# Query and key units of two attention layers: high and low activations side by side in one moving operand, two PSUM banks a unit

## The chip, the cores and the metric

One core of a Trainium2 chip runs the kernel. The metric is the device time of one execution in microseconds (us). TensorE (PE) multiplies, VectorE (DVE) and ScalarE (ACT) do the elementwise work, GpSimd and SyncE issue transfers. TensorE's weight loads (PEld) overlap its matmuls. Its results land in PSUM, which has eight banks of 128 partitions x 512 fp32.

## The reference

Four transformer layers work on 256 tokens of width 1024. Layers 0 and 1 are of another kind and are not touched. Layers 2 and 3 ("memory layers") are:

```python
xn = rms_norm_2(h, norm_mix[i])
mkv = rms_norm_2(mem, norm_mem[i]) @ w_mem_kv[i]      # keys, values of the memory: mk, mv
proj = xn @ w_in                                      # q, k, v of 12 heads (768 wide each), qm of 4 heads (256)
...                                                   # layer 2 only: f_logit, 12 columns
self_out = fox_attention(q, k, v, log_f)              # layer 3: moba_attention(q, k, v, slopes)
mem_out = memory_attention(qm, mk, mv)
h = h + concat(self_out, mem_out) @ w_out[i]
h = h + (silu(gate) * up) @ w_down[i]                 # of rms_norm_2(h, norm_ffn[i]) @ w_gate_up[i]
```

Everything is fp32. The kernel gets fp32 precision from three products of rounded parts: with W = W_high + W_low and x = x_high + x_low it computes W_high x_high + W_high x_low + W_low x_high.

## The kernel before

**Streams.** All weights pass through a ring of three slots (`RING` = 3) in one fixed order, 1 MB (a *unit*, 256 output columns) at a time: SyncE loads `raw`, ScalarE copies it rounded into `whigh` (`high`, L1105), VectorE subtracts (`low`, L1552) into `wlow`, TensorE multiplies. A slot's `whigh` can be overwritten when TensorE is through with the unit three earlier. `high(u)` and `low(u)` stand at fixed places of the ScalarE and VectorE programs, which are in order, as TensorE's is.

**The units of a memory layer.** They follow each other as `mk` (still in the layer before), `mv`, `qm`, in layer 2 also `f` (108 columns, `unit_rows`), then the steps s = 0 to 8: q0 k0 v0 q1 k1 v1 q2 k2 v2, then four units of `w_out` (s = 9 to 12) and the feed-forward part `ffn`. A q, k or qm unit has the weights stationary and gives, for each of two halves j of 128 output columns, a block [128, 256 tokens]. `unit_columns` computes both halves into the two halves of one bank, with 3 x 8 matmuls of 256 columns a half (`split3`, L388 to L390). The first half behind a norm (that of `qm`) is computed by `high_first` in another order, so that it can begin before all of `xn_low` is there.

**Attention between the units.** Between and inside the steps stand, for eight pairs of heads j (`PAIRS_OF_HEADS`; j = 0, 1 are the memory heads, which need `qm` and `mk`): `pair_logits(j)` behind step BEGIN[j] (L631), `pair_turned(j)` behind the step after (L653, transposes of the probabilities, which needs `prob_ready` from VectorE), `pair_values(j)` in the middle of the step after that (L667, which needs ScalarE's copies `f_pT`). BEGIN = (0, 1, 2, 3, 5, 6, 8, 9).

**Taking the results.** `spread_rstd(n)` on TensorE (L511) spreads the norm's factor over the partitions in bank 7, and ScalarE copies it into the tile `spread` (L1135). VectorE's `scaled` reads a unit's bank once, 512 columns, and multiplies by `spread` (L1594; with the factor 0.125 for queries L1596), which also frees the bank. `v` units are scaled and taken by ScalarE (`take_rows`, L1150). In layer 2, behind unit f, VectorE also computes a chain on 108 rows (L2079 to L2084), ScalarE takes its Exp and Ln (L1486, L1487, with table loads), and VectorE scans and splits it (L2128, L1611 to L1616). That chain stands in VectorE's queue ahead of the first probabilities (L2137, L2140).

**Banks.** `bank4()` takes the next of banks 0, 1, 6, 7 in turn; logits and values use 2 to 5. A unit waits (`fill`) until its bank's last user has released it. `spread_rstd` always uses bank 7.

**The wide form exists already** in `ffn`'s `up`: `xn` holds `xn_high` and `xn_low` side by side, so 8 matmuls of 512 columns (L544) give W_high x_high in the left half of a bank and W_high x_low in the right, and 8 of 256 (L547) add W_low x_high to the left. ScalarE copies the right half into `up_half` (L1173), VectorE adds the left (L1669) and multiplies by `spread` (L1674).

Of the kernel before, what the change touches and what calls it, by code (L numbers as in the profile page):

```python
# [112 lines left out]
def build(nc, A, out, scratch):  # L113
# [99 lines left out]
    f_bias = at("f_bias", [P, 1])  # L213
    mem, memT = at("mem", [P, TT, D]), at("memT", [P, KT, T])
    mem_spread = at("mem_spread", [P, T])
    end2 = place[0]
    row_gain = at("row_gain", [P, D], offset=ground + 6 * UNIT)
    up_half = at("up_half", [P, 4, T], offset=ground + 8 * UNIT)
# [8 lines left out]
    def copied(w):  # L227
# [29 lines left out]
    lb_max, lb_exp, lb_ready, key_ready, lng_ready, diff_ready, lexp_ready, level_ready = (  # L257
        sem(n) for n in ("lb_max", "lb_exp", "lb_ready", "key_ready", "lng_ready", "diff_ready", "lexp_ready", "level_ready"))
    att_clear, o_sq, o_sum, o_root, gate_silu = (sem(n) for n in ("att_clear", "o_sq", "o_sum", "o_root", "gate_silu"))
    f_parts, f_expd, rows_ready = sem("f_parts"), sem("f_expd"), sem("rows_ready")  # L260
    act_step, dve_step = sem("act_step"), sem("dve_step")
    out_stored, final_ready = sem("out_stored"), [sem(f"final_ready{n}") for n in range(4)]
# [9 lines left out]
    ab, cw, fox, moba = A["ab_w_in"][0], A["c_w_in"][0], A["w_in_fox_2"][0], A["w_in_moba_2"][0]  # L272
    STREAM, FIRST = [], {}
    OUT_TILES = {0: (4, 6, 0, 2), 1: (0, 2, 4, 6), 2: (6, 0, 2, 4), 3: (6, 0, 2, 4)}
    OUT_BANKS = {0: (0, 1, 6, 7), 1: (0, 1, 2, 3), 2: (0, 1, 6, 7), 3: (0, 1, 6, 7)}
    TURN_BANK = {0: 2, 1: 4, 2: 2, 3: 2}

    AB_UNITS = [("ikiw", 0)] + [(n[:-1], int(n[-1])) for n in
# [91 lines left out]
    def _(pe):  # L370
# [11 lines left out]
        def emptied(name):  # L382

            f = FILLS[name]
            pe.wait_ge(bank_empty[f.bank], f.now)
# [32 lines left out]
        def unit_columns(u, name, bank, ah, al, between=None):  # L418

            f, o = fill(name, bank)  # L420
            fetched(u)
            wh, wl = w_views(u, 256)
            for j in range(2):
                if j and between is not None:
                    between()
                if j == 0 and ah is xn_high and fresh[0] is not None:
                    high_first(o[:, 0:T], wh, wl)
                    continue
                for k in range(KT):
                    last = split3(o[:, j * T:(j + 1) * T], wh[:, k, j * P:(j + 1) * P],  # L430
                                  wl[:, k, j * P:(j + 1) * P], ah[:, k, :], al[:, k, :], k == 0, k == KT - 1)
            last.then_inc(bank_full[bank], 1)
            USED[u] = (bank_full[bank], f.now, 0)

        def unit_rows(u, name, bank):

# [502 lines left out]
        for l in (2, 3):  # L939
            pe.wait_ge(mem_ready, 1)  # L940
            f, o = fill(("mem_spread", l), 4)
            for t in range(TT):
                last = pe.matmul(o[:, t * P:(t + 1) * P], mem_rstd[:, t:t + 1].broadcast_to([P, P]), ident,
                                 start=True, stop=True)
            last.then_inc(bank_full[4], 1)
            unit_tokens(FIRST["mem", l] + 1, ("mv", l), bank4(), y_high, y_low)
            unit_columns(FIRST["qm", l], ("qm", l), bank4(), xn_high, xn_low)
            spread_rstd(5 + 3 * (l - 2))
            if l == 2:
                unit_rows(FIRST["f", l], ("f", l), bank4())  # L950

            accs = []
            for s in range(13):
                name, n = "qkv"[s % 3], s // 3

                def values():

                    for j, (kind, p) in enumerate(PAIRS_OF_HEADS):
                        if s == BEGIN[j] + 2:
                            emptied(("mv", l) if kind == "memory" else ("v", l, p // 2))  # L960
                            pair_values(l, j, f_mv if kind == "memory" else f_v)

                if s >= 9:
                    out_unit(l, s - 9, 6 + 3 * (l - 2), accs, values)
                elif name == "v":
                    unit_tokens(FIRST["v", l, n], ("v", l, n), bank4(), xn_high, xn_low, between=values)
                else:
                    unit_columns(FIRST[name, l, n], (name, l, n), bank4(), xn_high, xn_low, between=values)
                for j in range(8):
                    if s == BEGIN[j] + 1:  # L970
                        pair_turned(l, j)
                for j, (kind, p) in enumerate(PAIRS_OF_HEADS):
                    if s == BEGIN[j] and kind == "memory":
                        emptied(("mk", l))
                        emptied(("qm", l))
                        pair_logits(l, j, f_qm, f_mk)
                    elif s == BEGIN[j]:
                        if p == 0 and l == 2:
                            pe.wait_ge(rows_ready, 1)
                        emptied(("q", l, p // 2))  # L980
                        emptied(("k", l, p // 2))
                        pair_logits(l, j, f_q, f_k)
            ffn(l, 6 + 3 * (l - 2), 8 if l == 2 else None)

# [95 lines left out]
    def _(act):  # L1080
# [56 lines left out]
        def norm(n, done, gain, u):  # L1137

            norm_turned(n, xn_high, gain)
            act.wait_ge(x_done, done)  # L1140
            norm_rms(x, rms_ready)
            high(u)
            spread_rstd(n)

        def take_rows(u, name, dst, n=256, func=ACT.Copy):

# [300 lines left out]
        for l in (2, 3):  # L1447
# [11 lines left out]
            else:  # L1459
# [4 lines left out]
                norm_turned(8, xn_high, MIX2 + KT, (2, 3))  # L1464
                memory_taken(l)
            spread_rstd(5 + 3 * (l - 2))
            high(FIRST["qm", l] + RING)
            if l == 2:
                high(FIRST["f", l] + RING)
            h0 = A_HEADS + 16 * (l - 2)  # L1470
            for s in range(13):
# [5 lines left out]
                if s >= 9:  # L1477
                    if s < 12:
                        high(FIRST["out", l] + s - 9 + RING)
                elif name == "v":  # L1480
                    take_rows(FIRST["v", l, n], ("v", l, n), f_v[:, :, 256 * n:256 * (n + 1)])
                else:
                    high(FIRST[name, l, n] + RING)
                if s == 0 and l == 2:
                    act.wait_ge(f_parts, 1)
# [45 lines left out]
    def _(dve):  # L1531
# [56 lines left out]
        def scaled(name, dst, scale=None):  # L1588

            o, empty = full(name)  # L1590
            o3 = o[:, :].rearrange("p (j t) -> p j t", j=2)
            r = spread[:, :].unsqueeze(1).broadcast_to([P, 2, T])
            if scale is None:
                dve.tensor_tensor(dst, o3, r, ALU.mult).then_inc(empty, 1)  # L1594
            else:
                dve.scalar_tensor_tensor(dst, o3, scale, r, ALU.mult, ALU.mult).then_inc(empty, 1)  # L1596

        def norm_low(n, dst_high, dst_low, gain, parts=range(4)):
            for q in parts:
# [463 lines left out]
        for l in (2, 3):  # L2063
# [8 lines left out]
                              mem_spread[:, :].unsqueeze(1).broadcast_to([P, 2, T]), ALU.mult).then_inc(empty, 1)  # L2072
            low(FIRST["mem", l] + 1 + RING)
            emptied(("rstd", 5 + 3 * (l - 2)))
            take(FIRST["qm", l], ("qm", l), f_qm[:, :, :], 0.125)
            if l == 2:
                low(FIRST["f", l] + RING)
                o, empty = full(("f", l))
# [8 lines left out]
            for s in range(13):  # L2087
# [6 lines left out]
                        dve.tensor_tensor(y_low[:, k, :], psum[f.bank][:, 0:T], y_high[:, k, :].bitcast(F),  # L2094
                                          ALU.subtract).then_inc(bank_empty[f.bank], 1)
                if s < 9 and name == "q":
                    scaled(("q", l, n), f_q[:, 2 * n:2 * n + 2, :], 0.125)
                elif s < 9 and name == "k":
                    scaled(("k", l, n), f_k[:, 2 * n:2 * n + 2, :])
                for j, (kind, p) in enumerate(PAIRS_OF_HEADS):  # L2100
                    if s == BEGIN[j]:
                        cut = [slice(t * T, (t + 1) * T) if kind == "memory" else slice(0, P) if t == 0 else
# [106 lines left out]
```

## Time and profile before

| | |
|---|---|
| three timed runs | 1314.68, 1313.66, 1314.66 us; median 1314.66 |
| the profiled execution | 1311.25 us, of which the span from first to last instruction is 1309.4 |
| PE busy | 1279.9 us (98%) |
| DVE busy | 985.7 us (75%) |
| ACT busy | 742.9 us (57%) |
| chain that ended last | PE 86%, DVE 7%, ACT 4%, DMA 2%, issue 1% |
| granted TensorE clock | 0.997 mean |

Layer 2 takes its first unit at about 693 us and its feed-forward part begins at about 815; in layer 3 these are 1006 and 1119. Times in rows are from the start of the span. In rows of the timeline the number in front is the start, the second is the duration, "x8" is a merged run of eight instructions, and the bracket says how long the engine was idle before and who released it. Successive matmuls overlap (a row of 0.28 us may be followed by the next after 0.12 us), so their pace is read from starts. A row of the windows view has the stretch, its length, the busy time (and number of instructions) of PE, PEld, DVE, ACT and POOL, the granted TensorE clock as a share of 2.4 GHz, the busy share of the DMA engines, and GB/s.

### The profile page before, as it was taken

The page shows a single profiled execution, that of the slowest core. Times are in us where ns is not written, and L with a number is a line of the kernel's source. Part 1 is how long each engine was busy: PE and PEld are TensorE (multiplying, and loading weights), DVE is VectorE, ACT ScalarE, POOL GpSimd, SP SyncE. Part 2 cuts the span into 40 slices and gives each one's busy share as a digit, 9 for nine tenths or more (in the row PEclk, how much of TensorE's full clock was granted, in tenths as well). Part 3 has the DMA queues.
Part 4 walks back from the last instruction along what each step waited for, and adds up shares of the span by engine and source line. Part 5 has one row for each costly group of instructions (what it writes and reads, how often), then busy time and mean ns, then how long its engine had stood idle before and what let it go on. Part 6 is the DMA issues. An engine that isn't in the chain of part 4 may idle for free.

```text
span 1309.4 us, 21438 instructions
## 1 busy us (share of the span) xinstructions
PE 1279.9 (98%) x8154; PEld 1134.8 (87%) x8154; DVE 985.7 (75%) x1441; ACT 742.9 (57%) x1089; POOL 17.8 (1%) x34
## 2 busy tenths in 40 slices
PE   8999999999999999999999999999999999999998
PEld 7898888888899988788889787888889997888886
DVE  5785698888778777998887766866666665766665
ACT  5464565555778556755556555644446555644443
POOL 2000000000000001000000000000000000000000
PEclk9999999999999999999999999999999999999999
DMA  9553365555444347465546343655554544555551
GB/s 319 192 161 130 131 213 198 187 188 184 147 136 129 101 156 244 161 208 190 188 153 193 110 149 97 209 187 187 189 192 156 165 138 148 181 189 187 187 187 55
DMA packets 168919, 223.27 MB, mean 171 GB/s; under 512 B 5240, under 2 KB 150784, under 8 KB 168720
## 3 DMA queue, kind: packets, MB, share of 16 engines
q1 hardware_dynamic: 166480, 216.11, 50.2%
q0 software_dynamic: 1936, 5.54, 1.3%
q8 instruction: 49, 0.80, 0.3%
q10 hardware_dynamic: 432, 0.64, 0.1%
q14 instruction: 22, 0.18, 0.0%
HBM read 221.21 MB, written 1.06 MB: 170 GB/s over the span
## 4 chain that ended last, share of the span: by engine, by line
PE 86%; DVE 7%; ACT 4%; DMA 2%; issue 1%; DVEq 0%; ACTq 0%
PE bank L544 21%; PE bank L388 15%; PE bank L389 15%; PE bank L390 15%; PE bank L547 11%; DVE wlow L1552 2%; PE bank L872 2%; ACT whigh L1105 2%; PE bank L631 1%; PE bank L667 1%; PE bank L653 1%; DMA raw<-in_ffn_w_down 1%; PE bank L465 1%; ACT xs L1128 1%; DMA raw<-in_w_in_fox 0%
## 5 line engine op out<-in xcount | busy, mean ns | idle before, releaser
L1552 DVE TENSOR_TENSOR wlow<-raw,whigh 128x2048 fp32r<-128x2048 f32 (+1 forms) x203 | 462.3, 2280 | 145.0 <-ACT whigh L1105 144.5
L1105 ACT ACTIVATE whigh<-raw 128x2048 fp32r<-128x2048 f32 x202 | 385.7, 1912 | 262.9 <-PE bank L390 166.9
L544 PE MATMUL bank<-xn,whigh 128*128 128x512 f32 x1312 | 328.0, 392 | 1.8 <-DVE up_a L1669 1.8
L544 PEld LDWEIGHTS bank<-xn,whigh 128*128 128x128 f32 x1312 | 238.1, 189 | 46.3 <-DVE wlow L1552 2.2
L547 PEld LDWEIGHTS bank<-xn,wlow 128*128 128x128 f32 x1312 | 179.0, 190 | 12.8
L547 PE MATMUL bank<-xn,wlow 128*128 128x256 f32 x1312 | 182.9, 282 | 0.0
L388 PE MATMUL bank<-xn,whigh 128*128 128x256 f32 (+1 forms) x560 | 161.7, 289 | 0.3 <-ACT spread L1135 0.3
L389 PE MATMUL bank<-xn,whigh 128*128 128x256 f32 (+1 forms) x560 | 158.3, 283 | 0.0
L390 PE MATMUL bank<-xn,wlow 128*128 128x256 f32 (+1 forms) x560 | 158.2, 283 | 0.0
L388 PE MATMUL bank<-whigh,g_high 128*128 128x512 f32 x354 | 138.6, 391 | 4.5 <-DVE g_low L1705 3.7
L389 PE MATMUL bank<-wlow,g_high 128*128 128x512 f32 x354 | 137.8, 389 | 0.0
L390 PE MATMUL bank<-whigh,g_low 128*128 128x512 f32 x354 | 137.3, 388 | 0.0
L1173 ACT ACTIVATE up_half<-bank 128x256 f32<-128x256 f32 x168 | 57.7, 376 | 98.4 <-PE bank L547 98.3
L388 PEld LDWEIGHTS bank<-xn,whigh 128*128 128x128 f32 (+1 forms) x560 | 106.9, 191 | 7.1 <-issue 6.4
L389 PEld LDWEIGHTS bank<-xn,whigh 128*128 128x128 f32 (+1 forms) x560 | 107.1, 191 | 0.0
L390 PEld LDWEIGHTS bank<-xn,wlow 128*128 128x128 f32 (+1 forms) x560 | 107.0, 191 | 0.0
L388 PE MATMUL bank<-whigh,xn 128*128 128x256 f32 (+1 forms) x304 | 89.1, 293 | 2.9 <-DVE wlow L1552 2.9
L389 PE MATMUL bank<-wlow,xn 128*128 128x256 f32 (+1 forms) x304 | 86.5, 285 | 0.0
L390 PE MATMUL bank<-whigh,xn 128*128 128x256 f32 (+1 forms) x304 | 86.4, 284 | 0.0
L388 PEld LDWEIGHTS bank<-whigh,g_high 128*128 128x128 f32 x354 | 66.6, 188 | 18.2 <-DVE g_low L1705 3.5
L390 PEld LDWEIGHTS bank<-whigh,g_low 128*128 128x128 f32 x354 | 66.5, 188 | 14.1
L389 PEld LDWEIGHTS bank<-wlow,g_high 128*128 128x128 f32 x354 | 66.6, 188 | 12.0
(291 smaller groups left out, 1761.5 us busy)
## 6 DMA issues: line engine op xcount, KB each, us to landing
raw<-in_ffn_w_up SPq DMA_DIRECT2D x44, 1024.0 KB, 5.1
raw<-in_w_gate_up SPq DMA_DIRECT2D x44, 1024.0 KB, 5.1
raw<-in_ffn_w_down SPq DMA_DIRECT2D x22, 1024.0 KB, 4.9
raw<-in_w_down SPq DMA_DIRECT2D x22, 1024.0 KB, 4.9
raw<-in_c_w_in SPq DMA_DIRECT2D x16, 1024.0 KB, 5.5
raw<-in_ab_w_in SPq DMA_DIRECT2D x14, 1024.0 KB, 7.1
raw<-in_w_in_fox SPq DMA_DIRECT2D x10, 1024.0 KB, 5.4
raw<-in_w_in_moba SPq DMA_DIRECT2D x10, 1024.0 KB, 5.1
```

The costliest lines, as they stand in the source:

```text
L388: pe.matmul(o, lh, rh, start=start, stop=False)
L389: pe.matmul(o, lh, rl, start=False, stop=False)
L390: return pe.matmul(o, ll, rh, start=False, stop=stop)
L465: last = pe.transpose(o[:, kk * T + t * P:kk * T + (t + 1) * P], src[:, t, (2 * q + kk) * P:(2 * q + kk + 1) * P], ident)
L544: pe.matmul(o[:, :].rearrange("p (h t) -> p h t", h=2), wh[:, k, j * P:(j + 1) * P], xn[:, :, k, :], start=k == 0, stop=False)
L547: last = pe.matmul(o[:, 0:T], wl[:, k, j * P:(j + 1) * P], xn_high[:, k, :], start=False, stop=k == KT - 1)
L631: last = pe.matmul(o[e][:, c], q[r, p, t * P:(t + 1) * P], k[r, p, 0:n], start=whole or t == 0, stop=whole or (l == 3 and t == 1))
L653: last = pe.transpose(o[:, to:to + P], f_p[2 * (j % 2) + e][:, of:of + P], ident)
L872: last = pe.matmul(o[:, c * 64:(c + 1) * 64], h_k[:, h, own] if n == 7 else ec, ec.rearrange("p (b s m) -> p b s m", s=2, m=LEVELS[n])[:, ...
L1105: act.activation(whigh[s][:, 0:w], raw[s][:, 0:w], ACT.Copy).then_inc(w_high, 1)
L1173: act.activation(up_half[:, 2 * part + j, :], psum[f.bank][:, T:2 * T], ACT.Copy).then_inc(half_ready, 1)
L1552: dve.tensor_tensor(wlow[s][:, 0:w], raw[s][:, 0:w], whigh[s][:, 0:w].bitcast(F), ALU.subtract).then_inc(w_low, 1)
```

## The change

`unit_columns` gives way to `unit_wide` for `qm`, all q and all k units of layers 2 and 3 (14 units). A half is now computed as in `up`, into a bank of its own: two banks a unit. ScalarE's new `wide_half` copies the right half of each bank into `f_half` (two sets, taken in turn; it waits until the unit before last has been scaled). VectorE's `scaled_wide` adds left half and copy for each j, which releases the bank, and multiplies the sum by `spread` in SBUF. `pair_logits` now waits for the counter `unit_scaled`. `mk`, `mv`, `v`, `f` and the first half of `qm` keep their matmuls (that half is 16 into the left and 8 into the right). Two rows of `OUT_BANKS` follow from the new turn of the banks.

```diff
-    OUT_BANKS = {0: (0, 1, 6, 7), 1: (0, 1, 2, 3), 2: (0, 1, 6, 7), 3: (0, 1, 6, 7)}
+    OUT_BANKS = {0: (0, 1, 6, 7), 1: (0, 1, 2, 3), 2: (0, 1, 7, 6), 3: (6, 7, 0, 1)}
...
+        def unit_wide(u, name, banks, between=None):
+
+            fetched(u)
+            wh, wl = w_views(u, 256)
+            for j in range(2):
+                if j and between is not None:
+                    between()
+                f, o = fill(name + (j,), banks[j])
+                if fresh[0] is not None:
+                    high_parts(o, wh, wl).then_inc(bank_full[f.bank], 1)
+                    continue
+                for k in range(KT):
+                    pe.matmul(o[:, :].rearrange("p (h t) -> p h t", h=2), wh[:, k, j * P:(j + 1) * P], xn[:, :, k, :],
+                              start=k == 0, stop=False)
+                for k in range(KT):
+                    last = pe.matmul(o[:, 0:T], wl[:, k, j * P:(j + 1) * P], xn_high[:, k, :], start=False, stop=k == KT - 1)
+                last.then_inc(bank_full[f.bank], 1)
+            USED[u] = (bank_full[f.bank], f.now, 0)
...
-            unit_columns(FIRST["qm", l], ("qm", l), bank4(), xn_high, xn_low)
+            unit_wide(FIRST["qm", l], ("qm", l), (bank4(), bank4()))
...
-                    unit_columns(FIRST[name, l, n], (name, l, n), bank4(), xn_high, xn_low, between=values)
+                    unit_wide(FIRST[name, l, n], (name, l, n), (bank4(), bank4()), between=values)
...
-                        emptied(("q", l, p // 2))
-                        emptied(("k", l, p // 2))
+                        pe.wait_ge(unit_scaled, 7 * (l - 2) + 2 * (p // 2) + 3)
...
+        def wide_half(count, name):
+
+            if count >= 2:
+                act.wait_ge(unit_scaled, count - 1)
+            for j in range(2):
+                o, _ = full(name + (j,))
+                act.activation(f_half[:, count % 2, j, :], o[:, T:2 * T], ACT.Copy).then_inc(half_taken, 1)
...
             spread_rstd(5 + 3 * (l - 2))
+            wide_half(7 * (l - 2), ("qm", l))
             high(FIRST["qm", l] + RING)
...
                 else:
+                    wide_half(7 * (l - 2) + 2 * n + (2 if name == "k" else 1), (name, l, n))
                     high(FIRST[name, l, n] + RING)
...
+        def scaled_wide(count, name, dst, scale):
+
+            for j in range(2):
+                dve.wait_ge(half_taken, 2 * count + j + 1)
+                f = FILLS[name + (j,)]
+                dve.tensor_tensor(dst[:, j, :], psum[f.bank][:, 0:T], f_half[:, count % 2, j, :], ALU.add).then_inc(bank_empty[f.bank], 1)
+            for j in range(2):
+                emptied(name + (j,))
+            r = spread[:, :].unsqueeze(1).broadcast_to([P, 2, T])
+            if scale is None:
+                dve.tensor_tensor(dst, dst, r, ALU.mult).then_inc(unit_scaled, 1)
+            else:
+                dve.scalar_tensor_tensor(dst, dst, scale, r, ALU.mult, ALU.mult).then_inc(unit_scaled, 1)
```

TensorE at the start of layer 2, before: the end of `qm` (bank 1), the spread of the norm's factor (bank 7), the beginning of unit `f`.

```order
L390 MATMUL bank1<-xn_60,wlow2_57 128x256
L511 MATMUL bank7<-const_68,rstd_75 128x128 [waits bank_empty7,rstd_ready]
L511 MATMUL bank7<-const_68,rstd_75 128x128
L388 MATMUL bank6<-xn_60,whigh0_52 108x256 [waits w_low,bank_empty6]
L389 MATMUL bank6<-xn_60,whigh0_52 108x256
```

The same place after the change (L532 is the spread, L390 begins unit `f`).

```order
L449 MATMUL bank6<-xn_60,whigh2_54 128x512 [waits bank_empty6]
L449 MATMUL bank6<-xn_60,whigh2_54 128x512 x7
L452 MATMUL bank6<-xn_60,wlow2_57 128x256 x8
L532 MATMUL bank7<-const_68,rstd_75 128x128 [waits bank_empty7,rstd_ready]
L532 MATMUL bank7<-const_68,rstd_75 128x128
L390 MATMUL bank7<-xn_60,whigh0_52 108x256 [waits w_low,bank_empty7]
```

`qm` takes banks 1 and 6 now, so the turn brings unit `f` to bank 7, right behind the spread that is in bank 7 as well. In layer 3, which has no `f`, q0 stands there:

```order
L532 MATMUL bank7<-const_68,rstd_75 128x128 [waits bank_empty7,rstd_ready]
L532 MATMUL bank7<-const_68,rstd_75 128x128
L449 MATMUL bank7<-xn_60,whigh2_54 128x512 [waits bank_empty7,w_low]
L449 MATMUL bank7<-xn_60,whigh2_54 128x512 x7
L452 MATMUL bank7<-xn_60,wlow2_57 128x256 x8
L449 MATMUL bank0<-xn_60,whigh2_54 128x512 [waits bank_empty0]
```

Before the change q0 of layer 3 was in bank 6.

VectorE behind unit `f` of layer 2, before: the end of the chain on 108 rows, q0 scaled, the maxima of the first logits, the weights of q1, the scan.

```order
L2084 TENSOR_SCALAR xs_59<-xs_59 108x256
L1596 SCALAR_TENSOR_TENSOR f_q_149<-bank7,spread_79 128x512 [waits bank_full7,dve_step]
L2120 TENSOR_REDUCE negmax_81<-bank2 128x1 [waits bank_full2]
L2120 TENSOR_REDUCE negmax_81<-bank2 128x1
L2120 TENSOR_REDUCE negmax_81<-bank3 128x1 [waits bank_full3]
L2120 TENSOR_REDUCE negmax_81<-bank3 128x1
L1552 TENSOR_TENSOR wlow1_56<-raw1_50,whigh1_53 128x2048 [waits w_high]
L2128 SCALAR_TENSOR_TENSOR xs_59<-xs_59 108x256 [waits f_expd]
```

And after the change:

```order
L2129 TENSOR_SCALAR xs_59<-xs_59 108x256
L1633 TENSOR_TENSOR f_q_149<-bank0,f_half_169 128x256 [waits half_taken,dve_step]
L1633 TENSOR_TENSOR f_q_149<-bank1,f_half_169 128x256 [waits half_taken]
L1640 SCALAR_TENSOR_TENSOR f_q_149<-f_q_149,spread_79 128x512 [waits bank_empty1,bank_empty0]
L2165 TENSOR_REDUCE negmax_81<-bank2 128x1 [waits bank_full2]
```

One instruction has become three, ahead of all that follows.

## Rows read from the trace of the kernel before

**Rows 1.** Busy time of the engines in two stretches, layers 2 and 3 without `ffn`.
```profile
690.00:840.00 150.00, 144.81 (x1050) 128.84 (x1049) 103.95 (x182) 91.37 (x168) 0.00 (x0) 0.99 0.47 151
...
1000.00:1125.00 125.00, 122.64 (x926) 109.86 (x926) 81.01 (x147) 72.93 (x142) 0.55 (x1) 1.00 0.42 139
```

**Rows 2.** Timeline of PE: a narrow half (qm's second, layer 3), then two wide halves.
```profile
1015.16 0.28 PE L388 MATMUL bank<-xn,whigh 128*128 128x256 f32 x1
...
1018.04 0.60 PE L511 MATMUL bank<-const,rstd 128*128 128x128 f32 x4
...
862.79 2.00 PE L544 MATMUL bank<-xn,whigh 128*128 128x512 f32 x8
...
865.59 2.00 PE L544 MATMUL bank<-xn,whigh 128*128 128x512 f32 x8
```

**Rows 3.** Timeline, layer 2: unit f begins; ScalarE copies the spread.
```profile
705.70 0.36 PE L388 MATMUL bank<-xn,whigh 128*108 128x256 f32 x1
...
706.59 0.39 ACT L1135 ACTIVATE spread<-bank 128x256 f32<-128x256 f32 x1
```

**Rows 4.** Timeline, layer 3: q0 begins; ScalarE copies the spread.
```profile
1018.40 0.36 PE L388 MATMUL bank<-xn,whigh 128*128 128x256 f32 x1
...
1018.68 0.39 ACT L1135 ACTIVATE spread<-bank 128x256 f32<-128x256 f32 x1 [3.50 <-PE bank L511]
```

**Rows 5.** Timeline, layer 2, s = 9: v2 is taken; the first `w_out` unit begins.
```profile
785.06 0.82 ACT L1150 ACTIVATE f_v<-bank,rstd 128x256 f32<-128x256 f32 x2
...
786.20 0.47 PE L388 MATMUL bank<-whigh,y_high 128*128 128x512 f32 x1 [2.03 <-issue]
```

**Rows 6.** Timelines of PE, DVE and ACT, layer 2, q0's end to the first transposes.
```profile
714.47 1.13 PE L631 MATMUL bank<-f_mk,f_qm 64*128 64x256 f32 x8
...
724.42 1.94 PE L653 MATMUL bank<-const,f_p 128*128 128x128 f32 x8 [2.87 <-DVE f_p L2140]
...
712.98 2.29 DVE L1552 TENSOR_TENSOR wlow<-raw,whigh 128x2048 fp32r<-128x2048 f32 x1 [1.87 <-ACT whigh L1105]
...
716.82 0.69 DVE L1596 SCALAR_TENSOR_TENSOR f_q<-bank,spread 128x512 f32<-128x512 f32 x1
...
720.95 0.68 DVE L2128 TENSOR_TENSOR_SCAN xs<-xs 108x256 f32<-108x256 f32 x1
...
714.63 1.91 ACT L1105 ACTIVATE whigh<-raw 128x2048 fp32r<-128x2048 f32 x1 [1.69 <-PE bank L390]
...
719.59 0.42 ACT L1487 ACTIVATE xs<-xs 108x256 f32<-108x256 f32 x1
```

**Rows 7.** Windows of layer 2: behind the wait for the probabilities; over that at s = 9.
```profile
724.42:728.00 3.58, 3.58 (x17) 2.74 (x17) 1.18 (x3) 2.32 (x3) 0.00 (x0) 0.56 0.38 127
...
783.00:786.30 3.30, 1.27 (x13) 0.75 (x12) 2.10 (x7) 3.05 (x6) 0.00 (x0) 1.00 0.47 162
```

**Rows 8.** Timelines of ACT and DVE in `ffn` of layer 2: a half copied, added, multiplied.
```profile
871.37 0.38 ACT L1173 ACTIVATE up_half<-bank 128x256 f32<-128x256 f32 x1 [2.41 <-PE bank L547]
...
871.34 0.88 DVE L1669 TENSOR_TENSOR up_b<-bank,up_half 128x256 f32<-128x256 f32 x2
872.32 0.69 DVE L1674 TENSOR_TENSOR up_b<-up_b,spread 128x512 f32<-128x512 f32 x1
```

**Rows 9.** Timeline of DVE, layer 2, s = 3: q1 scaled; logits of pair 3 masked.
```profile
744.26 0.69 DVE L1596 SCALAR_TENSOR_TENSOR f_q<-bank,spread 128x512 f32<-128x512 f32 x1 [1.24 <-PE bank L390]
745.93 1.02 DVE L2108 TENSOR_TENSOR f_p<-bank,const 128x384 f32<-128x384 f32 x2 [0.97 <-PE bank L639]
```

**Rows 10.** Timelines, layer 2, s = 4 to 5: ScalarE copies transposed probabilities; TensorE uses them.
```profile
754.75 0.85 ACT L1493 ACTIVATE f_pT<-bank 128x384 f32<-128x384 f32 x2
...
756.27 0.87 PE L667 MATMUL bank<-f_pT,f_v 128*64 128x256 f32 x8
```

**Rows 11.** Timelines, layer 3: the last probabilities of pair 0; their transposes.
```profile
1030.17 0.62 DVE L2140 TENSOR_SCALAR f_p<-f_p,expinv 128x256 f32<-128x256 f32 x2
...
1031.25 1.04 PE L653 MATMUL bank<-const,f_p 128*128 128x128 f32 x8
```

More of the change, by code:

```diff
@@ L215, in build @@
     mem_spread = at("mem_spread", [P, T])
+    f_half = at("f_half", [P, 2, 2, T])
     end2 = place[0]
@@ L259, in build @@
     att_clear, o_sq, o_sum, o_root, gate_silu = (sem(n) for n in ("att_clear", "o_sq", "o_sum", "o_root", "gate_silu"))
+    half_taken, unit_scaled = sem("half_taken"), sem("unit_scaled")
     f_parts, f_expd, rows_ready = sem("f_parts"), sem("f_expd"), sem("rows_ready")
@@ L974, in _ @@
                         emptied(("mk", l))
-                        emptied(("qm", l))
+                        pe.wait_ge(unit_scaled, 7 * (l - 2) + 1)
                         pair_logits(l, j, f_qm, f_mk)
@@ L2074, in _ @@
             emptied(("rstd", 5 + 3 * (l - 2)))
-            take(FIRST["qm", l], ("qm", l), f_qm[:, :, :], 0.125)
+            scaled_wide(7 * (l - 2), ("qm", l), f_qm[:, :, :], 0.125)
+            low(FIRST["qm", l] + RING)
             if l == 2:
@@ L2096, in _ @@
                 if s < 9 and name == "q":
-                    scaled(("q", l, n), f_q[:, 2 * n:2 * n + 2, :], 0.125)
+                    scaled_wide(7 * (l - 2) + 2 * n + 1, ("q", l, n), f_q[:, 2 * n:2 * n + 2, :], 0.125)
                 elif s < 9 and name == "k":
-                    scaled(("k", l, n), f_k[:, 2 * n:2 * n + 2, :])
+                    scaled_wide(7 * (l - 2) + 2 * n + 2, ("k", l, n), f_k[:, 2 * n:2 * n + 2, :], None)
                 for j, (kind, p) in enumerate(PAIRS_OF_HEADS):
```

## The prediction

> **What bounds the kernel now.** I read the page's shares first: PE is busy for 98% of the span and 86% of the chain that ended last, so time moves only if TensorE's program gets shorter or its idle time changes. The windows view then says how much idle time the touched stretches hold [rows 1]: 150.00 - 144.81 = 5.19 us in layer 2 and 125.00 - 122.64 = 2.36 us in layer 3, with DVE busy for 69% and 65% of them and ACT for 61% and 58%. So TensorE sets the end, but the two others are full enough that work put ahead of something TensorE waits for can show. The timeline says where the 5.19 us are: 2.87 us before the first transposes of layer 2, which wait for VectorE's probabilities [rows 6], and 2.03 us before the first `w_out` unit, which waits for v2 to be taken out of its bank [rows 5]; what is left is a few tenths in the norm. A third view, granted clock by stretch, shows a price that idle time alone does not: after the 2.87 us of waiting the clock is 0.56 on average for 3.58 us, after the 2.03 us it stays at 1.00 [rows 7]. 0.56 is a mix of the two levels 1.2 and 2.4 GHz, with 0.88 of the stretch at the lower: 0.88 x 3.58 = 3.15 us, half of which, 1.6 us, is lost.
>
> **The matmuls.** A narrow half is 24 matmuls and takes 1018.04 - 1015.16 = 2.88 us, 120 ns each. A wide half, 8 of 512 columns and 8 of 256, takes 865.59 - 862.79 = 2.80 us [rows 2]. `ffn` has the same `xn`, the same shapes and also two engines reading PSUM beside it, so I take its pace without correction. The gain is 0.08 us a half. 14 units have 28 halves; the first half of `qm` is computed as before in both layers, so 26 change: 26 x 0.08 = 2.1 us, of which layer 2 and layer 3 have 13 halves each. This is the whole gross gain, and it is only 0.16% of the time. Bounds: 2 x 120 = 240 ns of narrow pace give way to some 230 ns of wide, and the starts are given to 0.01 us, so 0.07 to 0.09 a half, 1.8 to 2.3 us.
>
> The Trainium skill, page "TensorE: Matmul & The Clock Gate", section "Back-to-back issue gap", gives a pace of N/2.4 + 2.5 ns, by which the two forms differ by only the fixed part of eight matmuls: an estimate of 0.02 us a half and 0.5 us in all. The trace disagrees (0.08 us a half), and I go by the trace.
>
> **What the new turn of the banks adds.** This is the first place where TensorE loses. Layer 2: unit f is now in bank 7, behind the spread, which ScalarE has to copy out first. Before, f started at 705.70 and ScalarE's copy ran from 706.59 to 706.98 [rows 3]. Nothing in ScalarE's queue up to that copy is changed. From the end of a ScalarE read to the TensorE instruction that needed the bank, the trace shows 786.20 - (785.06 + 0.82) = 0.3 us [rows 5]. So f starts at 707.3, 1.6 us later than before. Layer 3: q0 is in bank 7 there. The copy is released by TensorE's spread, which comes 0.08 earlier (one wide half), so it ends at 1018.68 + 0.39 - 0.08 = 1018.99, and q0 starts at 1019.3 in place of 1018.40 [rows 4], 0.9 us later. Queued behind these on TensorE is everything. Bounds: a faster handoff of 0.2 takes off 0.1 each; no reason allows less, as the copy and its place are unchanged.
>
> **Layer 2 up to the probabilities.** The 1.6 us do not count in full, since TensorE has 2.87 us to wait later on; what counts is when the probabilities come. q0 ended at 714.47 [rows 6] and now ends at 714.47 + 1.6 - 0.16 = 715.9. Two engines lead from there to the probabilities.
> - VectorE: the weights of v0 start at 712.98 after 1.87 us of idle time, released by ScalarE, and that hides the added work for `qm`. The chain on 108 rows is unchanged and q0's scaling comes at 716.82. It was one instruction of 0.69 us. It becomes two adds and a product, which in `ffn` run from 871.34 to 872.32 + 0.69 = 873.01, 1.67 us [rows 8]: 0.98 us more. q0's last half is there by then (715.9 + 0.2 + 0.4). The scan moves from 720.95 to 721.9.
> - ScalarE: the weights of q1 started at 714.63. They move by q0's 1.44 us and by one copy of up to 0.38, to 716.4, 1.8 us. The Exp and Ln behind them, with their table loads, end at 719.59 + 0.42 + 1.8 = 721.8, just before the scan wants them at 721.9. Their slack of 0.9 us is used up.
> So the probabilities come 0.9 to 1.0 us later; I take 0.95. TensorE, which was ready at 721.55, is ready at 721.55 + 1.6 - 0.32 = 722.8 and waits until 725.4: 2.6 us in place of 2.87.
>
> **Behind that.** Four wide units are left in layer 2, 8 x 0.08 = 0.64 us gained, and in layer 3 twelve halves behind the wait, 0.96 us. Is a new wait hidden there? In s = 3 VectorE's scaling was released at 744.26 and the next logits were ready at 745.93, 1.67 us later [rows 9]. The new form needs, from the same release, the copy, its add and the product: 871.37 to 873.01 = 1.64 us [rows 8]. It just fits; without that cover it would cost its 0.98 us a unit. ScalarE's queue shifts by at most 0.38 us a unit. The nearest use is that of the transposed probabilities: copied by 755.60, used at 756.27 [rows 10], so 0.67 us become 0.3. In layer 3 the last probabilities of pair 0 were ready at 1030.79 [rows 11]. They shift by 0.74 with q0's end (0.9 - 0.16) and by up to 0.5 of VectorE's longer scaling, part of whose 0.98 fell into idle time before: 1032.0. Their transposes are the second four of a run that started at 1031.25 and now starts at 1031.25 + 0.9 - 0.32 = 1031.8, so the second four are due at 1032.3. Hidden, by 0.3. The wait of 2.03 us for v2 stays: v is taken as before, and all four banks are waited for ahead of the first matmul in whatever order `OUT_BANKS` has them.
>
> **Sum.** Layer 2: + 0.95 - 0.64 = + 0.3. Layer 3: + 0.9 - 0.96 = - 0.06. Together + 0.25 us against the profiled execution's 1311.25. The timed runs lie 3.4 us above that one, which I take to be no matter of the kernel, so 1314.66 + 0.25 = 1314.9.
>
> **The rivals.**
> - *The low clock does not come* (A). The idle time that brought it shrinks from 2.87 to 2.6 us, and 2.03 us did not bring it [rows 7]. Then layer 2 gains 1.6 us: - 1.35, 1313.3. For it speaks that 2.6 lies between, and that the three times, 1.0 us apart, would allow that it comes in some executions only; against, that 2.6 is nearer the one that did. 0.18. The Trainium skill, page "TensorE: Matmul & The Clock Gate", section "What's actually happening", says that the clock is judged on a rhythm of its own that does not restart with a kernel, by which the same idle time could bring the low level in one execution and not in the next; no row here shows that.
> - *The gain comes in full* (B): the delays at bank 7 are taken up, in layer 2 because the probabilities keep their time, in layer 3 because ScalarE's copy comes sooner. - 2.1 us, 1312.6; with A - 3.7, 1311.0, the only way to clearly faster. Against it stand the copy's row and the unchanged queue ahead of it. 0.10, with A 0.04 of these.
> - *The new waits cost the clock* (C, the slower side). TensorE now idles at bank 7, 1.6 us in layer 2 and about 1 us in layer 3, where it never did. If such a gap brings the lower level for 3.15 us, each costs 1.6 us: + 0.25 + 3.2 = + 3.4, 1318.1, or + 1.9 for one. It decides if 1.6 us of idle time is enough; the 2.03 us with a clock of 1.00 speak against. 0.12, half of it for both.
> - *Covers that just fit do not* (D): the places with 0.1 to 0.3 us left each lose a few tenths, in eight units + 1 to + 2.5, 1316.5. 0.12.
> - *As summed*, 0.48.
>
> **How the numbers follow.** A measurement of this kernel can tell 0.2%, 2.6 us, from no change. Faster by more needs A with B (0.04) or something that I have not seen, for instance another placement of the clock's changes elsewhere in the program: 0.11. Slower by more needs C twice, the upper end of D, or the unseen: 0.13. The rest, 0.76, is within it. The sum's own range is 1314.0 to 1315.9 (pace 0.3 either way, probabilities 0.5, handoffs 0.2). The range reaches over A, half of B and most of D, and to the single case of C: 1312.4 to 1317.2.
>
> **What would show it.** Wide halves at 2.80 us each; f of layer 2 behind 1.5 us of idle time and q0 of layer 3 behind about 0.9, both released by the copy of `spread`; the first transposes of layer 2 about 1 us later against the start of the layer, with 2.6 us of idle time, and the stretch behind them at a clock near 0.56; no new wait of TensorE between there and `w_out`. The prediction is wrong if the halves take 2.88 or 2.60 us, if the clock stays at 1.00 behind the transposes or falls behind bank 7, or if logits or values wait in the steps of s = 1 to 8.

## The result and the profile after

| | before | changed |
|---|---|---|
| timed runs | 1313.66 us (1310.85 to 1314.75, 7 runs) | 1317.74 us (1316.78 to 1318.53, 7 runs) |
| ratio, changed to before | | 1.0032, 95% interval 1.0021 to 1.0044 |
| the profiled execution | 1311.25 us, clock 0.997 | 1317.35 us, clock 0.994 |

The change costs 0.32%, some 4 us. The forecast was + 0.25 us. The time lies outside the stated range of 1312.4 to 1317.2 us. The traces are 6.1 us apart instead of 4, because the profiled execution of the kernel before was 2.4 us under its median and that of the changed kernel 0.4 us.

The page of the changed kernel: TensorE has 208 instructions fewer, and its span is 6.1 us longer.

```profile
span 1315.5 us, 21093 instructions
PE 1283.4 (98%) x7946; PEld 1126.3 (86%) x7946; DVE 996.7 (76%) x1469; ACT 751.1 (57%) x1117; POOL 17.8 (1%) x34
```

Who kept TensorE waiting in layer 2 of the changed kernel (us in total, times, longest):

```profile
PE bank L449 <- DVE f_mk L2115: 3.0, 1, 3.0
PE bank L674 <- DVE f_p L2185: 2.7, 2, 2.3
PE bank L390 <- issue: 2.0, 1, 2.0
PE bank L390 <- ACT spread L1155: 0.5, 1, 0.5
PE bank L486 <- DVE x L1684: 0.3, 1, 0.3
```

The first row is a wait that neither kernel before nor forecast has: the wide matmuls L449 wait for VectorE's `f_mk`, the taking of the unit `mk`. TensorE's timeline shows whose matmuls they are, second half of `qm`, first four rows, and what follows:

```profile
701.48 1.12 PE L547 MATMUL bank<-xn,whigh 128*128 128x256 f32 x8
705.63 3.19 PE L449 MATMUL bank<-xn,whigh 128*128 128x512 f32 x8 [3.03 <-DVE f_mk L2115]
708.61 1.63 PE L452 MATMUL bank<-xn,wlow 128*128 128x256 f32 x8
710.08 0.60 PE L532 MATMUL bank<-const,rstd 128*128 128x128 f32 x4
711.16 0.37 PE L390 MATMUL bank<-xn,whigh 128*108 128x256 f32 x1 [0.47 <-ACT spread L1155]
...
729.01 0.63 PE L674 MATMUL bank<-const,f_p 128*128 128x128 f32 x4 [2.34 <-DVE f_p L2185]
730.02 0.88 PE L674 MATMUL bank<-const,f_p 128*128 128x128 f32 x4 [0.38 <-DVE f_p L2185]
...
790.81 0.47 PE L390 MATMUL bank<-whigh,y_high 128*128 128x512 f32 x1 [2.03 <-issue]
...
820.81 0.63 PE L486 MATMUL bank<-const,x 128*128 128x128 f32 x4 [0.28 <-DVE x L1684]
```

`mk` lies in bank 6, where the layer before computed it. In the kernel before, VectorE took it just as late, and nobody minded, since the next user of bank 6 was unit f at 705.70 [rows 3]; `qm`'s second half ran in bank 1 from 702.47. Timelines of DVE and PE before, in layer 2, and of DVE in layer 3:

```profile
704.91 0.69 DVE L2071 TENSOR_TENSOR f_mk<-bank,mem_spread 128x512 f32<-128x512 f32 x1
...
702.47 0.28 PE L388 MATMUL bank<-xn,whigh 128*128 128x256 f32 x1
...
1012.78 0.68 DVE L2071 TENSOR_TENSOR f_mk<-bank,mem_spread 128x512 f32<-128x512 f32 x1
```

Now that half is in bank 6 and waits until 705.63. VectorE takes `mk` when it did before (timeline of DVE, changed kernel), and the half begins as soon as that has ended:

```profile
704.89 0.68 DVE L2115 TENSOR_TENSOR f_mk<-bank,mem_spread 128x512 f32<-128x512 f32 x1
```

In layer 3 of the kernel before the taking ends at 1013.46, ahead of the half's start at 1015.16 [rows 2], and the changed kernel has no such wait there. Windows of the changed kernel (columns as before, the clock is the third from the end):

```profile
702.44:705.63 3.19, 0.16 (x3) 0.00 (x1) 1.99 (x4) 3.16 (x6) 0.00 (x0) 1.00 0.02 6
705.63:709.50 3.87, 3.87 (x13) 3.23 (x14) 2.29 (x1) 1.05 (x3) 0.00 (x0) 0.59 0.88 266
729.01:733.00 3.99, 3.61 (x17) 2.25 (x17) 2.20 (x7) 3.44 (x6) 0.00 (x0) 0.66 0.22 74
790.81:794.00 3.19, 3.19 (x9) 2.53 (x10) 3.12 (x7) 1.44 (x7) 0.00 (x0) 0.64 0.02 5
```

Three idle stretches are each followed by one at the lower clock: 0.59, 0.66, 0.64. In the kernel before only the middle one was [rows 7]. So the layers' difference can be laid out, each stretch from start to start, layer 2 from its first transposes (692.51 before, 692.49 after):

| stretch of TensorE, layer 2 (us) | before | changed | difference |
|---|---|---|---|
| to the start of qm's second half | 9.96 | 13.14 | + 3.2, wait at bank 6 |
| that half | 2.87 | 4.45 | + 1.6, low clock (- 0.08 from the pace) |
| spread, to the start of f | 0.36 | 1.08 | + 0.7, wait at bank 7 |
| f, q0, k0, to the first transposes | 18.72 | 17.85 | - 0.9, part of the delay absorbed |
| to the first `w_out` matmul | 61.78 | 61.80 | 0.0, shorter halves against a second wait |
| `w_out`, to the last norm transposes | 28.41 | 30.00 | + 1.6, low clock |
| sum | 122.10 | 128.32 | + 6.2 |

From there to the same place in layer 3 it is 304.38 us before (814.61 to 1118.99) and 304.39 after. So in these two traces all of the loss is in layer 2. Of its 6.2 us, the 1.6 us at `w_out` stand behind an idle time that the change did not touch: it is 2.03 us in both, and only the clock behind it differs.

### The profile page after: what moved, and what is told of

Same layout as the page of the kernel before. It is cut to its first block, busy times and chain, and to the rows that moved or that the text cites. A ratio compares the mean times of both kernels' runs of the same rounds, so it can differ in the third digit from the quotient of the medians.

```text
span 1315.5 us, 21093 instructions
## 1 busy us (share of the span) xinstructions
PE 1283.4 (98%) x7946; PEld 1126.3 (86%) x7946; DVE 996.7 (76%) x1469; ACT 751.1 (57%) x1117; POOL 17.8 (1%) x34
## 4 chain that ended last, share of the span: by engine, by line
PE 88%; DVE 5%; ACT 4%; DMA 2%; issue 1%; SPq 0%; DVEq 0%; ACTq 0%
PE bank L565 22%; PE bank L390 14%; PE bank L391 13%; PE bank L392 13%; PE bank L568 11%; PE bank L449 4%; PE bank L893 2%; PE bank L452 2%; DVE wlow L1582 2%; ACT whigh L1125 2%; PE bank L652 1%; PE bank L688 1%; PE bank L674 1%; DMA raw<-in_ab_w_in 1%; DMA raw<-in_ffn_w_down 1%
## 5 line engine op out<-in xcount | busy, mean ns | idle before, releaser
L390 PE MATMUL bank<-whigh,g_high 128*128 128x512 f32 x354 | 138.5, 391 | 4.1 <-DVE g_low L1749 4.1
L390 PE MATMUL bank<-xn,whigh 128*128 128x256 f32 (+1 forms) x352 | 101.3, 288 | 1.0 <-DVE wlow L1582 0.5
L391 PE MATMUL bank<-xn,whigh 128*128 128x256 f32 (+1 forms) x352 | 99.5, 283 | 0.0
L392 PE MATMUL bank<-xn,wlow 128*128 128x256 f32 (+1 forms) x352 | 99.5, 283 | 0.0
L390 PE MATMUL bank<-whigh,xn 128*128 128x256 f32 (+1 forms) x304 | 88.6, 291 | 1.6 <-DVE wlow L1582 1.6
L390 PEld LDWEIGHTS bank<-whigh,g_high 128*128 128x128 f32 x354 | 66.6, 188 | 17.6 <-DVE g_low L1749 3.5
L390 PEld LDWEIGHTS bank<-xn,whigh 128*128 128x128 f32 (+1 forms) x352 | 67.2, 191 | 3.2 <-issue 1.5
L390 PE MATMUL bank<-whigh,y_high 128*128 128x512 f32 (+1 forms) x168 | 63.8, 380 | 4.7 <-issue 4.2
L391 PEld LDWEIGHTS bank<-xn,whigh 128*128 128x128 f32 (+1 forms) x352 | 67.3, 191 | 0.0
```

What stands on the lines that cost most here:

```text
L390: pe.matmul(o, lh, rh, start=start, stop=False)
L391: pe.matmul(o, lh, rl, start=False, stop=False)
L392: return pe.matmul(o, ll, rh, start=False, stop=stop)
```

## The experiments

All times are medians, each set against runs of the kernel before on the same chip in the same rounds: 1313.14 us for experiments 1, 2, 3 and 7, 1313.53 us for 4, 5, 6 and 8, which ran on another chip.

**1. qm's second half in another bank.**

```diff
-            unit_wide(FIRST["qm", l], ("qm", l), (bank4(), bank4()))
+            unit_wide(FIRST["qm", l], ("qm", l), (bank4(), bank4() - 1))
```

> The changed kernel with one edit: the second half of qm goes to bank 5 in place of bank 6, in both layers; the turn of all other banks is as in the changed kernel. In the changed kernel's trace that half waits 3.03 us in layer 2 for VectorE to take mk out of bank 6, and the stretch behind it runs at a mean clock of 0.59. Theory 1 (bank 6 is the cause): wait and low clock go, f of layer 2 waits some 1.6 us at bank 7 as predicted, and the time is that of the kernel before within 1.5 us, 3 to 5 us under the changed kernel. Rival (the longer taking of the units by ScalarE and VectorE is the cause, in all steps): less than 1.5 us under the changed kernel, and still 0.2% over the kernel before.

Measured: 1312.70 us, ratio to before 0.9995 (0.998 to 1.001). The timeline:

```profile
702.69 2.00 PE L449 MATMUL bank<-xn,whigh 128*128 128x512 f32 x8
704.53 1.11 PE L452 MATMUL bank<-xn,wlow 128*128 128x256 f32 x8
705.48 0.60 PE L532 MATMUL bank<-const,rstd 128*128 128x128 f32 x4
707.26 0.37 PE L390 MATMUL bank<-xn,whigh 128*108 128x256 f32 x1 [1.17 <-ACT spread L1155]
...
725.10 0.63 PE L674 MATMUL bank<-const,f_p 128*128 128x128 f32 x4 [2.34 <-DVE f_p L2185]
726.11 0.63 PE L674 MATMUL bank<-const,f_p 128*128 128x128 f32 x4 [0.38 <-DVE f_p L2185]
726.66 1.14 PE L652 MATMUL bank<-f_mk,f_qm 64*128 64x256 f32 x8
...
785.35 0.47 PE L390 MATMUL bank<-whigh,y_high 128*128 128x512 f32 x1 [2.03 <-issue]
815.39 0.63 PE L486 MATMUL bank<-const,x 128*128 128x128 f32 x4 [0.27 <-DVE x L1684]
```

Without the wait at bank 6 the kernel is nearly what the forecast had described. The half takes 2.79 us, f begins behind an idle stretch released by the copy of `spread`, and layer 2, which began at 692.74, lasts 122.65 us, + 0.55 against before where + 0.3 was forecast. That the two compare so closely is in part chance: each trace has one stretch at the lower clock in this layer, before behind the transposes, here behind the 2.03 us ahead of `w_out`. Of the loss of some 4 us it takes back all that can be measured. The rival written down with it, that the loss lies in the longer taking of all units, falls: that work is all still there.

**2. No wait at bank 7 either.** The turn of the banks goes on with 6, so that f and q0 no longer stand behind the spread in bank 7.

```diff
-    2: (0, 1, 7, 6), 3: (6, 7, 0, 1)}
+    2: (6, 7, 0, 1), 3: (1, 6, 7, 0)}
...
-            unit_wide(FIRST["qm", l], ("qm", l), (bank4(), bank4()))
+            unit_wide(FIRST["qm", l], ("qm", l), (bank4(), 5))
```

> As the last one, and the turn of the banks goes on with 6 behind qm, so that f (layer 2) and q0 (layer 3) are in bank 6 and no longer in bank 7 behind the spread; the order of the w_out banks follows. Theory 1: neither half nor f nor q0 waits; against the kernel before layer 3 gains its 13 halves, 1.0 us, and layer 2 gains 1.0 us less the 0.95 us by which the probabilities come later; together 1 us less than before (0 to 2), 0.5 to 1.5 under the run with bank 5 alone. Rival: no difference to that run, because the idle time only moves to the first transposes.

Measured: 1311.01 us, 0.9986 (0.997 to 1.0001); 1.7 us under experiment 1, slightly more than the 0.5 to 1.5 expected, with intervals that overlap. The trace is clearer: neither f nor q0 waits, and the idle time before the first transposes of layer 2 grows.

```profile
723.89 1.94 PE L674 MATMUL bank<-const,f_p 128*128 128x128 f32 x8 [3.40 <-DVE f_p L2185]
```

3.40 us in place of 2.87 [rows 6]. These transposes begin 32.06 us after the layer's start, 31.91 before and 32.36 in experiment 1: against the kernel before, the shorter matmuls only lengthen this wait. All eight go in one run now, without experiment 1's second wait. From the end of layer 2 to the same place in layer 3 it is 303.55 us (815.10 to 1118.65), 0.8 less than before and than in experiment 1 (304.36).

**3. The wait filled with work.** 26 extra matmuls into the free bank 5 stand ahead of the half that waits; nobody reads their result, and nothing is left out.

```diff
+                if j and name == ("qm", 2):
+                    pe.wait_ge(bank_empty[5], filled[5])
+                    for n in range(26):
+                        pe.matmul(psum[5][:, 0:T], wh[:, n % KT, P:2 * P], xn_high[:, n % KT, :], start=True, stop=True)
                 f, o = fill(name + (j,), banks[j])
```

> The changed kernel with 26 throwaway matmuls of 256 columns into the free bank 5 ahead of qm's second half in layer 2 (3.1 us of work whose result nobody reads), so that TensorE waits for bank 6 no longer idle but busy. Theory (the price of the wait is its 3.03 us and half of a stretch at the lower clock): the wait's place and length in time stay, the clock behind it is 1.00, and the kernel is 1.6 us (1 to 2.2) under the changed one. Rival (the slow stretch behind the wait is the matmuls' own, or the queues'): no difference.

Measured: 1314.79 us, ratio to before 1.0009 (0.9995 to 1.0024), against 1317.62 for the changed kernel in the later rounds (experiment 4). TensorE and its clock:

```profile
701.38 3.28 PE L447 MATMUL bank<-xn,whigh 128*128 128x256 f32 x26
704.56 2.11 PE L453 MATMUL bank<-xn,whigh 128*128 128x512 f32 x8
...
708.54 0.37 PE L390 MATMUL bank<-xn,whigh 128*108 128x256 f32 x1 [0.47 <-ACT spread L1159]
```

```profile
702.40:705.50 3.10, 3.10 (x23) 2.85 (x23) 2.24 (x3) 3.10 (x5) 0.00 (x0) 1.00 0.14 12
705.50:709.50 4.00, 3.53 (x26) 3.13 (x25) 2.35 (x3) 1.51 (x5) 0.00 (x0) 1.00 0.96 300
```

The half begins 3.18 us behind the first of them, as late as in the changed kernel; only the idleness is gone, and with it the low clock. From the end of the first half (701.38, 702.44) to f are 7.16 us, where the changed kernel has 8.72: 1.6 us, as expected. The medians differ by more, 2.8 us. The two were not timed in the same rounds or on the same chip, and experiments 4 and 6 show that the price of this wait in clock differs from execution to execution. At an equal clock the two kernels agree: six runs of this one at a mean clock of 0.997 have a median of 1314.07 us, and the changed kernel's one run at 0.997 took 1313.99. So what the filling takes away is clock, and the wait itself stays.

**4. The changed kernel again.**

> The changed kernel once more, unaltered, on the chip and in the rounds of the three that follow. From its first seven runs: 0.2 to 0.5% over the kernel before. If the scatter of single runs is that of the lower clock's stretches, time and mean granted clock of the runs lie on a line, for both kernels with about 1.3 us for each 0.001 of clock, and at an equal clock the changed kernel is 1 to 3 us above the kernel before.

Measured: 1317.62 us, 1.0026 (1.0015 to 1.0036). The loss stands. In this execution the stretch behind bank 6 was wholly at the lower level, and the half and the spread took 712.00 - 705.41 = 6.6 us to f, in place of 5.5 in the first trace of this kernel and 4.0 in experiment 3 (704.56 to 708.54), where the clock stayed up. So the low clock cost 2.6 us here and 1.6 there. Timeline of PE, then windows:

```profile
705.41 3.78 PE L449 MATMUL bank<-xn,whigh 128*128 128x512 f32 x8 [3.03 <-DVE f_mk L2115]
...
712.00 0.37 PE L390 MATMUL bank<-xn,whigh 128*108 128x256 f32 x1 [0.47 <-ACT spread L1155]
```

```profile
702.44:705.63 3.19, 0.22 (x1) 0.22 (x2) 1.99 (x4) 3.16 (x5) 0.00 (x0) 0.80 0.00 0
705.63:709.50 3.87, 3.87 (x11) 3.10 (x12) 2.29 (x1) 0.83 (x3) 0.00 (x0) 0.50 0.92 274
```

Over all runs of the kernel before, time follows the mean clock: median 1310.2 us where it was 0.998 (10 runs), 1313.6 at 0.995 (10 runs), 1314.9 at 0.994 (15 runs), some 1.2 us for 0.001. The changed kernel's seven runs at 0.993 have a median of 1317.9, where that of before has 1315.0 (6 runs). At 0.994, 0.995 and 0.997, with three, one and one runs of the changed kernel, the difference is 2.5, 2.1 and 2.4 us; only at 0.992, with two runs of before, there is none. So at an equal clock it is 2 to 3 us slower, within the 1 to 3 expected. A part of the loss is idle time, a part a lower clock.

**5. The kernel before, chain moved.** In layer 2, ScalarE's Ln goes behind the Exps of pair 0, VectorE's scan and splitting behind the probabilities of pair 0.

```diff
                     link(act.activation(f_exp, f_abs, ACT.Exp))
-                    act.activation(f_ln, f_exp, ACT.Ln, bias=1.0).then_inc(f_expd, 1)
...
                                 act.nop().then_inc(empty, 1)
+                if s == 0 and l == 2:
+                    act.activation(f_ln, f_exp, ACT.Ln, bias=1.0).then_inc(f_expd, 1)
...
-                if s == 0 and l == 2:
-                    dve.wait_ge(f_expd, 1)
-                    link(dve.tensor_tensor_scan(f_cum, f_ln, f_min, 0.0, ALU.add, ALU.subtract))
-                    split_rows(f_cum)
...
                             last.then_inc(prob_ready, 1)
+                if s == 0 and l == 2:
+                    dve.wait_ge(f_expd, 1)
+                    link(dve.tensor_tensor_scan(f_cum, f_ln, f_min, 0.0, ALU.add, ALU.subtract))
+                    split_rows(f_cum)
```

> The kernel before (narrow units) with the one reordering in layer 2: Ln, scan and splitting behind the first probabilities. If the reordering is what makes the reordered wide kernel fast, this one shows it too: the 2.87 us of idle time at the first transposes fall under 1 us, no low clock behind them, 3 to 5 us under the kernel before, and 0.5 to 2 us over the reordered wide kernel, which has its shorter halves besides. Rival: it only undoes a loss that the wide form brought, and the narrow kernel gains less than 1.5 us.

Measured: 1309.80 us, 0.997 (0.9959 to 0.9981). The wait at the transposes:

```profile
721.16 1.35 PE L653 MATMUL bank<-const,f_p 128*128 128x128 f32 x8 [1.18 <-DVE f_p L2137]
```

1.18 us in place of 2.87, slightly more than the "under 1" expected, and eight transposes in 1.35 us in place of 1.94. The window behind them has the full clock:

```profile
721.16:725.16 4.00, 3.90 (x29) 3.15 (x30) 3.83 (x11) 3.98 (x5) 0.00 (x0) 1.00 0.82 266
```

The gain of 3.7 us lies in the 3 to 5 expected. The chain's place was a loss of the kernel before.

**6. The changed kernel, chain moved.** The same edit.

> The changed kernel, with its bank 6 and bank 7, and that reordering. The wait of qm's second half stands ahead of all that is reordered and keeps its 3.0 us and its low clock; the idle time at the first transposes (2.3 and 0.4 us) falls under 1 us. 3 to 4 us under the changed kernel, within 1.5 us of the kernel before, 5 us over the run that has both remedies. Rival: the wait at bank 6 had been hidden in the later idle time, and removing the latter gains nothing.

Measured: 1313.44 us, 0.9996 (0.9984 to 1.0009), 4.2 us under the changed kernel. The wait at bank 6 is untouched, as expected. But the low clock that was expected behind it did not come in this execution; timeline of PE, then the window from the half to f:

```profile
705.45 2.12 PE L449 MATMUL bank<-xn,whigh 128*128 128x512 f32 x8 [3.04 <-DVE f_mk L2116]
...
709.43 0.37 PE L390 MATMUL bank<-xn,whigh 128*108 128x256 f32 x1 [0.47 <-ACT spread L1155]
```

```profile
705.45:709.43 3.98, 3.51 (x20) 2.97 (x20) 2.29 (x1) 1.49 (x5) 0.00 (x0) 1.00 0.87 266
```

From the half to f it is 3.98 us, as in experiment 3. So three traces with the same 3.0 us of idle time at bank 6 have clocks of 0.59, 0.50 and 1.00 behind it, which cost 1.6 us, 2.6 us and nothing. The idle time comes each time, its price in clock does not.

**7. Experiment 2, chain moved.** Both banks' waits and the chain out of the way.

> The run with qm in bank 5 and f, q0 in bank 6, and in layer 2 the chain on 108 rows is moved behind the first probabilities: ScalarE takes the Ln behind the Exps of pair 0, VectorE scans and splits behind the probabilities of pair 0. If, as predicted, the first transposes of layer 2 wait for VectorE's queue and ScalarE's table loads, they come some 1.5 to 2.5 us sooner, their idle time falls under 2 us and the clock behind them stays up (another 1.6 us): 2 to 4 us under the run before it and 3 to 5 us under the kernel before. Rival: the Exp with its maxima is the bound there, and less than 1 us is gained.

Measured: 1307.31 us, 0.9955 (0.9937 to 0.9974): 5.8 us under the kernel before where 3 to 5 were expected, and faster than both kernels.

```profile
721.80 1.35 PE L674 MATMUL bank<-const,f_p 128*128 128x128 f32 x8 [1.01 <-DVE f_p L2182]
```

Against the narrow kernel with the chain moved (experiment 5) it is 2.5 us less by the medians, 2.0 by the ratios to before: about the 2.1 us of the shorter halves. Against experiment 6 it is 6.1 us less by the medians, 5.4 by the ratios. That is not the price of the two banks alone. The waits that are gone are 3.04 and 0.47 us in layer 2 and 0.57 in layer 3; the profiled execution of experiment 6 also has a low stretch behind the 2.03 us ahead of `w_out` (a clock of 0.57 over 4 us), that of experiment 7 has none.

**8. Experiment 7, v2 taken first.**

```diff
         def take_rows(u, name, dst, n=256, func=ACT.Copy):
 
-            high(u + RING)
+            late = name in (("v", 2, 2), ("v", 3, 2))
+            if not late:
+                high(u + RING)
...
             last.then_inc(empty, 1)
+            if late:
+                high(u + RING)
```

> The reordered wide kernel (qm in bank 5, f and q0 in bank 6) with one more edit: in both memory layers ScalarE takes the last v unit out of its bank ahead of the next weights instead of behind them. The 2.03 and 2.20 us of idle time ahead of the first w_out matmul, which the trace gives no releaser for, fall to some 0.3 to 0.5 us if they are the wait for that bank: 3 to 3.6 us under the run without the edit, and up to 3 more where the clock fell behind those gaps. Rival (it is another wait, the weights or the values of the memory heads): no gain, or a loss because the next weights come 0.8 us later.

Measured: 1302.88 us, 0.9925 (0.9906 to 0.9944). The first `w_out` matmuls of layers 2 and 3:

```profile
778.97 0.47 PE L390 MATMUL bank<-whigh,y_high 128*128 128x512 f32 x1 [0.17 <-issue]
...
1080.94 0.47 PE L390 MATMUL bank<-whigh,y_high 128*128 128x512 f32 x1 [0.34 <-issue]
```

The idle time is 0.17 us in place of 2.03, and in layer 3 0.34 in place of 2.20, where 0.3 to 0.5 were expected; against experiment 7 the time falls by 4.4 us by the medians, on two chips. So the idle time that the view books as "issue" was the wait for v2's bank. This is the best version: 10.7 us under the kernel before.

## Why the prediction was wrong

**The step that failed** is "What the new turn of the banks adds. This is the first place where TensorE loses". It is the second place. The forecast followed bank 7 through the new turn, f and q0 behind the spread, and did not ask who had bank 6 last when `qm`'s second half takes it. It is `mk`, computed in the layer before and released by VectorE at 705.6, 3.2 us after the half could start. The sum had no term for it: + 3.2 us of waiting, and a low clock behind it that cost 1.6 us in the first trace, 2.6 in experiment 4 and nothing in experiment 6. Experiment 1 takes this one wait away and arrives 0.05% under the kernel before (interval - 0.2 to + 0.1%), where the forecast was + 0.02%.

**Confirmed.** The pace: 702.69 to 705.48 is 2.79 us for the half, 0.08 less than before. Layer 3: - 0.06 forecast, + 0.01 measured from trace to trace, with 0.56 us of idle time before q0. Layer 2 without bank 6: + 0.3 forecast, + 0.55 measured. The wait at bank 7, in experiment 1: f starts 14.52 us after the layer's start (707.26 - 692.74), 13.19 before, so 1.3 later where 1.6 was forecast. In the changed kernel itself the wait adds only 0.7 between the spread and f, since the spread is late too and finds ScalarE idle: 4.04 us ahead of the copy, in ScalarE's timeline. No new wait in s = 1 to 8: the covers that just fit did fit. The 2.03 us for v2 stayed, and experiment 8 shows the cause that the forecast gave.

**The probabilities.** The forecast had them 0.95 us later. In experiment 1 the transposes begin 32.36 us after the layer's start (725.10 - 692.74) against 31.91: 0.45 later. A second wait of 0.38 follows for the other head, which the forecast did not have: from the first transposes to the next logits it is 1.56 us (725.10 to 726.66), in layer 3 of the same trace, without a wait, 0.97 (1032.44 to 1033.41). Together 1.05 us: the delay was right, how it is spread over the two heads was not. The clock behind them is 1.00 in the profiled execution of experiment 1, 0.66 in the changed kernel, 0.56 before.

**The rivals.** The one on the slower side, C, named a mechanism that made part of the loss: idle time at a bank brings the lower clock. But it placed it at bank 7, and the 0.5 to 1.2 us of idle time there brought the lower clock in no trace. It came behind bank 6, with 3.03 us of idle time. Another 1.6 us came behind the old 2.03 us ahead of `w_out`, which had left the clock alone in the profiled execution of before. A, no low clock behind the transposes, did not happen in the changed kernel; it did in the trace of experiment 1. B and D did not happen.

**Still open.** How much of the 4 us is the clock and how much the waiting differs from execution to execution, and no run here shows what decides whether the clock falls behind a given wait. At an equal clock 2 to 3 us of the loss remain.

## What to carry to other kernels

When a change lengthens the stay in a ring of buffers or takes two where one was, list for each new user the last user of that very buffer, back across the boundary of the stage, and read from the trace when it is released: a lazy release costs nothing until somebody wants the buffer sooner. A wait of 3 us was dearer than its length in two of three traces, because the clock fell behind it. And the idle time that absorbs a gain is worth removing first: the chain's place brought 3.7 us and v2's 4.4, the wide form some 2.

## What the hardware showed

The same idle time does not always bring the low clock. In layer 2, ahead of `w_out`, TensorE idled 2.03 us in the profiled executions of both kernels and of experiments 1, 2, 3, 5, 6 and 7. The mean clock over the 4 us behind it was 1.00 before and in experiment 7, and 0.57 to 0.61 in the six others, as in experiment 1:

```profile
785.35:789.35 4.00, 4.00 (x11) 3.18 (x12) 3.50 (x8) 1.44 (x7) 0.00 (x0) 0.59 0.15 26
```

At the same place in layer 3 the idle time was 2.08 to 2.20 us, and of nine profiled executions (all but experiment 8's) only that of experiment 5 had a low clock behind it (0.59). None of the waits of 0.47 to 1.18 us in the rows above, at bank 7 and at the transposes, was followed by a low clock.

The Trainium skill, page "TensorE: Matmul & The Clock Gate", section "What's actually happening", says that the clock is judged on a rhythm that does not restart with the kernel. The traces agree with it in that idle times of the same length had different clocks behind them; the rhythm itself is shown by no run here.

Single runs of the kernel before spread over 1309.49 (mean clock 0.998) to 1318.69 us (0.992), more than the change under study is worth.
